# Twelve modulation slabs moved from the convolution mixer into the latent attention, on four column groups of TensorE

### What does this kernel compute?

```python
def second_block(x, c, w_ada, b_ada, norm_g, w_in, sinks, w_out, final_g):
...
    cond = jax.nn.silu(c)                                  # [1, 1024]
    for l in range(DEPTH_2):                               # one layer
        mod = cond @ w_ada[l] + b_ada[l]                   # [1, 3072]
        shift, scale, gate = jnp.split(mod, 3, axis=-1)
        h = rmsnorm_2(x, norm_g[l]) * (1.0 + scale[:, None, :]) + shift[:, None, :]
        proj = h @ w_in[l]
...
        x = x + gate[:, None, :] * y
    return rmsnorm_2(x, final_g)

def mla_attention(h, cos, sin, w_dq_dkv, q_norm_g, w_uq, kv_norm_g, w_ukv, w_o):   # 16 heads, T = 512
...
    q = (rmsnorm(cq, q_norm_g) @ w_uq).reshape(b, t, MLA_HEADS, QK_NOPE + QK_ROPE)
...
        s = jnp.where(kpos[None, :] <= qpos[:, None], s, NEG)
        p = jax.nn.softmax(s, axis=-1).astype(v.dtype)
        return jnp.einsum("bhqk,bkhd->bqhd", p, v)
```

### Which lines change?

The slabs of `ada` leave their place and are interleaved with the query slabs: one per head for heads 1 to 12, behind the scores and queries of the head and ahead of the transposes of the head before. The vector is padded to 32 columns (one of `c_silu` and 31 zeros). The eight matmuls of a slab go to four column groups, two for each, which leave four partial sums on 128 partitions of one bank; the matmul with ones that turns them into columns adds all 128 partitions. With the modulation slabs gone, the first slab of `pc_out` is split right behind the last of `kv0`. The hi and lo buffers now alternate by the count of split slabs (`pair_of`), the query tiles alternate between two banks instead of four, the splits of query slabs move from even to odd heads, and the sum that ends `mod` comes behind the last head.

```diff
+ORDER = []
 for _name, _count in STAGES:
+    if _name == "uq":
+        ORDER += [("uq", 0), ("uq", 1)]
+        for _h in range(1, 13):
+            ORDER += [("uq", _h // 2 + 1)] * (_h % 2 == 0) + [("ada", _h - 1)]
+    elif _name != "ada":
+        ORDER += [(_name, _s) for _s in range(_count)]
...
+def pair_of(n):
+
+    return splits_before(n) % 2
...
+            nc.gpsimd.memset(c_pad[:, :, :], 0.0).then_inc(c_pad_zero, 1)
...
+            nc.gpsimd.tensor_copy(c_pad[:, :, 0:1], c_silu[:, :].rearrange("p (k a) -> p k a", a=1)).then_inc(c_pad_ready, 1)
...
-            def ada_row(u, step=0):
-                n = FIRST["ada"] + u
-                pe.wait_ge(raw_loaded[n % 2], 8 * step + 16 * (n // 2 + 1))
-                w = view(raw[n % 2], DT, 256)
-                for k in range(DT):
-                    m = mm(bank[4 + u % 2][0:1, 0:256], c_silu[:, k:k + 1], w[:, k, :], k == 0, k == DT - 1)
-                m.then_inc(slab_half, 2)
...
+            def ada_row(u):
...
+                n = AT["ada", u]
+                pe.wait_ge(raw_loaded[n % 2], 16 * (n // 2 + 1))
+                if u == 0:
+                    pe.wait_ge(c_pad_ready, 1)
+                else:
+                    pe.wait_ge(ada_copied, u)
+                w = view(raw[n % 2], DT, 256)
+                for step in range(2):
+                    for g in range(4):
+                        k = 2 * g + step
+                        m = mm(ada_rows[32 * g:32 * g + 32, 0:256], c_pad[:, k, :], w[:, k, :], step == 0, step == 1,
+                               tile_position=(0, 32 * g))
+                m.then_inc(slab_half, 2)
+
+            def ada_columns(u):
+
+                pe.wait_ge(ada_copied, u + 1)
+                for j in range(2):
+                    c = 2 * u + j
+                    m = mm(ada_sums[:, c:c + 1], fb[u % 2][:, j * P:(j + 1) * P], ones[:, 0:1], True, True)
+                m.then_inc(ada_cols, 1)
...
                     scores(h)
                     if h % 2 == 0 and h // 2 + 1 < MH // 2:
                         queries(h // 2 + 1)
+                if 2 <= h <= COUNT["ada"] + 1:
+                    ada_columns(h - 2)
+                if 1 <= h <= COUNT["ada"]:
+                    ada_row(h - 1)
                 if h:
                     turn(h - 1)
                     values(h - 1)
+            pe.wait_ge(mod_done, 1)
             linear("mla_o", (lo_lo, 0))
...
-                    if h % 2 == 0 and h // 2 + 2 <= MH // 2:
-                        split(FIRST["uq"] + h // 2 + 2)
+                    if h == 0 or h % 2 and 3 <= h // 2 + 2 <= MH // 2:
+                        split(uq_slab(h // 2 + 2))
...
+                if 1 <= h <= COUNT["ada"]:
+                    u = h - 1
+                    act.wait_ge(slab_half, 2 * (AT["ada", u] + 1))
+                    wait(act, ada_cols, u - 1)
+                    a(fb[u % 2][:, 0:256], ada_rows[:, 0:256], ACT.Copy).then_inc(ada_copied, 1)
```

More of the change, by code:

```diff
@@ L45, with is_ada, uq_slab @@
 SLAB = 2048
[L48 to L52, removed]
-for _name, _count in STAGES:
-    FIRST[_name], COUNT[_name] = NSLAB, _count
-    NSLAB += _count
+STAGES = [("pc_in", 6), ("kv0", 8), ("pc_out", 4), ("wq0", 4), ("wo0", 4), ("up0", 22), ("down0", 12), ("dq", 3),
+          ("ukv", 2), ("uq", 8), ("ada", 12), ("mla_o", 4), ("wq1", 4), ("kv1", 8), ("wo1", 4), ("up1", 22),
+          ("down1", 12), ("w_in", 13), ("w_out", 4)]
+COUNT = dict(STAGES)
+ORDER = []
+for _name, _count in STAGES:
+    if _name == "uq":
[4 more added lines that the diff above has]
+        ORDER += [(_name, _s) for _s in range(_count)]
+AT = {_slab: _n for _n, _slab in enumerate(ORDER)}
+FIRST = {_name: AT[_name, 0] for _name, _ in STAGES}
+NSLAB = len(ORDER)
+def is_ada(n):
+    return ORDER[n][0] == "ada"
+SPLIT_SLABS = [_n for _n in range(NSLAB) if not is_ada(_n)]
 def splits_before(n):
-    return n - min(max(n - FIRST["ada"], 0), COUNT["ada"])
+    return sum(m < n for m in SPLIT_SLABS)
+def pair_of(n):
+    return splits_before(n) % 2
 def slab_columns(n):
-    if 0 <= n - FIRST["uq"] < COUNT["uq"]:
+    stage, s = ORDER[n]
+    if stage == "uq":
         return QL // P * 2 * QKD
-    if n == FIRST["dq"] + 1:
+    if stage == "dq" and s == 1:
         return DT * 160
-    for down in ("down0", "down1"):
-        if 0 <= n - FIRST[down] < COUNT[down] and (n - FIRST[down]) % 3 == 2:
-            return (FT - 16) * 256
-    return SLAB
+    if stage in ("down0", "down1") and s % 3 == 2:
+        return (FT - 16) * 256
+    return SLAB
+def uq_slab(pair):
+    return AT["uq", pair] if pair < COUNT["uq"] else FIRST["mla_o"]
 DQ_SLABS = (1, 2, 0)
 DQ_TILES = (2, 3, 4, 5, 0, 1)
-def is_ada(n):
-    return 0 <= n - FIRST["ada"] < COUNT["ada"]
 POOL_AT = (2, 4, 6, 7)
@@ L243, in build @@
         r_sin = put("rope_sin", [P, T])
+        c_pad = put("c_pad", [P, DT, 32])
         ends.append(here[0])
@@ L299, in build @@
         csilu_done = sem("csilu_done")
+        c_pad_zero = sem("c_pad_zero")
+        c_pad_ready = sem("c_pad_ready")
         ada_copied = sem("ada_copied")
@@ L439, in hold, with uq_bank @@
                 eng.nop(nofuse=True)
+        def uq_bank(h):
+            return bank[(TILE0["uq"] + h % 2) % 4]
+        ada_rows = bank[(TILE0["uq"] + 2) % 4]
+        ada_sums = bank[(TILE0["uq"] + 3) % 4]
         def param(name, i=0):
@@ L709, in _ @@
             squares("mix1")
+            nc.gpsimd.memset(c_pad[:, :, :], 0.0).then_inc(c_pad_zero, 1)
+            pool.wait_ge(c_pad_zero, 1)
+            pool.wait_ge(csilu_done, 1)
+            nc.gpsimd.tensor_copy(c_pad[:, :, 0:1], c_silu[:, :].rearrange("p (k a) -> p k a", a=1)).then_inc(c_pad_ready, 1)
             squares("ckv")
@@ L768, in slab @@
                 pe.wait_ge(lo_done, splits_before(n) + 1 + step)
-                wh, wl = view(w_hi[n % 2], nk, width), view(w_lo[n % 2], nk, width)
+                wh, wl = view(w_hi[pair_of(n)], nk, width), view(w_lo[pair_of(n)], nk, width)
                 for i, (tile, c0, cn) in enumerate(tiles):
@@ L838, in memory @@
                     pe.wait_ge(lo_done, splits_before(n) + 1)
-                    wh, wl = view(w_hi[n % 2], DT, 256), view(w_lo[n % 2], DT, 256)
+                    wh, wl = view(w_hi[pair_of(n)], DT, 256), view(w_lo[pair_of(n)], DT, 256)
                     for j in range(2):
@@ L855, in _ @@
                 mm(o, pw_lo[:, g, :], pooled_hi[:, g, :], False, True).then_inc(pool_out, 1)
-            pe.wait_ge(csilu_done, 1)
-            pe.wait_ge(y_lo, 4)
-            def ada_row(u, step=0):
-                n = FIRST["ada"] + u
-                pe.wait_ge(raw_loaded[n % 2], 8 * step + 16 * (n // 2 + 1))
-                w = view(raw[n % 2], DT, 256)
-                for k in range(DT):
-                    m = mm(bank[4 + u % 2][0:1, 0:256], c_silu[:, k:k + 1], w[:, k, :], k == 0, k == DT - 1)
-                m.then_inc(slab_half, 2)
[L868 to L885, removed]
             for i in range(4):
@@ L956, in ffn @@
                         pe.wait_ge(lo_done, splits_before(n) + 1 + 6 * it)
-                        wh, wl = view(w_hi[n % 2], nk, 256), view(w_lo[n % 2], nk, 256)
+                        wh, wl = view(w_hi[pair_of(n)], nk, 256), view(w_lo[pair_of(n)], nk, 256)
                         for j in range(2):
@@ L988, in _ @@
                 pe.wait_ge(lo_done, splits_before(n) + 1)
-                wh, wl = view(w_hi[n % 2], 2, 1024), view(w_lo[n % 2], 2, 1024)
+                wh, wl = view(w_hi[pair_of(n)], 2, 1024), view(w_lo[pair_of(n)], 2, 1024)
                 for i in range(12):
@@ L1013, in queries @@
             def queries(pair):
-                n = FIRST["uq"] + pair
+                n = AT["uq", pair]
                 pe.wait_ge(lo_done, splits_before(n) + 1)
-                wh, wl = view(w_hi[n % 2], 3, 192), view(w_lo[n % 2], 3, 192)
+                wh, wl = view(w_hi[pair_of(n)], 3, 192), view(w_lo[pair_of(n)], 3, 192)
                 for j in range(2):
-                    slab_tile("uq", n, 2 * pair + j, bank[(TILE0["uq"] + 2 * pair + j) % 4][0:QKD, :], 3,
+                    if pair:
+                        pe.wait_ge(tile_free, TILE0["uq"] + 2 * pair + j - 1)
+                    slab_tile("uq", n, 2 * pair + j, uq_bank(2 * pair + j)[0:QKD, :], 3,
                               lambda k: (wh[:, k, j * QKD:(j + 1) * QKD], wl[:, k, j * QKD:(j + 1) * QKD]),
                               lambda k: (cq_hi[:, k, :], cq_lo[:, k, :]),
-                              ready=(split_lo, SPLIT0["cq"]) if pair + j == 0 else None)
+                              ready=(split_lo, SPLIT0["cq"]) if pair + j == 0 else None, free=pair == 0)
+            def ada_row(u):
[18 more added lines that the diff above has]
+                m.then_inc(ada_cols, 1)
             def lq_place(kind, h, j):
@@ L1232, in split @@
                     return
-                last = n - 2 - (COUNT["ada"] if is_ada(n - 2) else 0)
+                k = splits_before(n)
```

(23 more changed lines are left out.)

### What did one profiled run look like?

How to read it: one execution, slowest core, us unless ns; L and a number is a source line. 1 busy time by engine, 2 the same in 40 slices (tenths; PEclk the granted TensorE clock), 3 DMA queues, 4 the chain that set the end, 5 groups by cost and what they waited for, 6 DMA issues and landing times.

```text
span 2007.5 us, 22255 instructions
## 1 busy us (share of the span) xinstructions
PE 1843.6 (92%) x8470; PEld 1428.0 (71%) x8470; DVE 1106.5 (55%) x1448; ACT 687.0 (34%) x1003; POOL 214.7 (11%) x196
## 2 busy tenths in 40 slices
PE   5988899989999999889899999999999979987788
PEld 4775477778888887555567977788888859864467
DVE  6589754465555324765545544655563473335574
ACT  4221323333333212245433342333331121246562
POOL 1321030110000111133412003000000000000000
PEclk8989999999999999899999999999999989999889
DMA  4244522123233222100112422222223313310001
GB/s 156 84 127 147 167 97 71 47 80 105 84 104 104 94 95 77 33 24 13 63 38 81 135 83 84 78 95 99 85 98 100 102 55 105 101 52 1 0 1 63
DMA packets 156408, 162.12 MB, mean 81 GB/s; under 512 B 2903, under 2 KB 153872, under 8 KB 156336
## 3 DMA queue, kind: packets, MB, share of 16 engines
q1 hardware_dynamic: 155775, 160.44, 24.6%
q0 software_dynamic: 240, 0.53, 0.1%
q10 hardware_dynamic: 320, 0.16, 0.0%
HBM read 158.76 MB, written 2.10 MB: 80 GB/s over the span
## 4 chain that ended last, share of the span: by engine, by line
PE 79%; DVE 11%; issue 4%; ACT 3%; DMA 2%; POOL 1%; DVEq 0%; ACTq 0%; POOLq 0%
PE bank L742 78%; DMA w_raw<-in_w_ada_dram 1%; DVE cv L1617 1%; DVE w_lo L1534 1%; DVE h_lo L1560 1%; ACT sw_p L1227 1%; ACT h_hi L1227 1%; DVE rstd L1552 1%; DVE mla_pT L1937 1%; ACT sb_w L1227 0%; ACT mla_p L1227 0%; PE bank L1046 0%; DVE nmax L1923 0%; DVE sw_p L2038 0%; ACT w_hi L1227 0%
## 5 line engine op out<-in xcount | busy, mean ns | idle before, releaser
L742 PE MATMUL bank<-h_hi,w_hi 128*128 128x512 f32 (+1 forms) x1464 | 581.4, 397 | 45.9 <-DVE h_lo L1534 14.2
L742 PE MATMUL bank<-h_hi,w_lo 128*128 128x512 f32 (+1 forms) x1464 | 573.2, 392 | 0.0
L742 PE MATMUL bank<-h_lo,w_hi 128*128 128x512 f32 (+1 forms) x1464 | 573.1, 391 | 0.0
L1534 DVE TENSOR_TENSOR w_lo<-w_raw,w_hi 128x2048 fp32r<-128x2048 f32 (+2 forms) x144 | 327.2, 2272 | 281.5 <-ACT w_hi L1227 281.0
L1227 ACT ACTIVATE w_hi<-w_raw 128x2048 fp32r<-128x2048 f32 (+2 forms) x144 | 261.0, 1813 | 532.8 <-PE bank L742 527.9
L742 PEld LDWEIGHTS bank<-h_hi,w_hi 128*128 128x128 f32 (+1 forms) x1464 | 276.5, 189 | 123.9 <-issue 38.0
L742 PEld LDWEIGHTS bank<-h_lo,w_hi 128*128 128x128 f32 (+1 forms) x1464 | 277.0, 189 | 57.6 <-issue 1.9
L742 PEld LDWEIGHTS bank<-h_hi,w_lo 128*128 128x128 f32 (+1 forms) x1464 | 276.4, 189 | 58.4
L742 PE MATMUL bank<-g_lo,w_hi 128*128 128x512 f32 x352 | 136.9, 389 | 0.0
L742 PE MATMUL bank<-g_hi,w_lo 128*128 128x512 f32 x352 | 136.9, 389 | 0.0
L742 PE MATMUL bank<-g_hi,w_hi 128*128 128x512 f32 x352 | 136.9, 389 | 0.0
(11 more groups left out here) (313 smaller groups left out, 2511.4 us busy)
## 6 DMA issues: line engine op xcount, KB each, us to landing
w_raw<-in_ffn_w_up_dram SPq DMA_DIRECT2D x44, 1024.0 KB, 5.0
w_raw<-in_xa_wkv_dram SPq DMA_DIRECT2D x16, 1024.0 KB, 5.3
w_raw<-in_ffn_w_down_dram SPq DMA_DIRECT2D x16, 1024.0 KB, 5.2
w_raw<-in_w_in_dram SPq DMA_DIRECT2D x13, 1024.0 KB, 5.2
w_raw<-in_w_ada_dram SPq DMA_DIRECT2D x12, 1024.0 KB, 5.1
w_raw<-in_xa_wq_dram SPq DMA_DIRECT2D x8, 1024.0 KB, 5.1
w_raw<-in_xa_wo_dram SPq DMA_DIRECT2D x8, 1024.0 KB, 5.2
w_raw<-in_pc_w_in_dram SPq DMA_DIRECT2D x6, 1024.0 KB, 5.1
```

Source lines behind the costliest of these rows:

```text
L742: return nc.tensor.matmul(o, w, v, start=start, stop=stop, **kw)
L1534: return tt(lo_, v, hi.bitcast(f32), SUB)
```

### How long did it take before?

| what | before |
|---|---|
| median of 3 runs | 2011.23 us |
| span of the profiled execution | 2007.5 us |
| TensorE busy | 1843.6 us (92%) |
| VectorE busy | 1106.5 us (55%) |
| ScalarE busy | 687.0 us (34%) |
| DMA, mean | 81 GB/s |
| chain that ended last | 79% TensorE, 11% VectorE, 2% DMA |

### What happened to the run time?

Change in run time: +0.81%.

The kernel after takes 2026.58 us, the median of 4 runs (2026.43 to 2028.64), against 2011.81 us for the kernel before in the same comparison: a ratio of 1.0081, 95% interval 1.0062 to 1.0100. It is slower by about 15 us.

The account below looks back on a forecast made before the run. VectorE's convolution was taken to limit the gain at the slabs' old place, and nearly saturated TensorE to set the price in the latent attention: 2011 - 5 + 29 - 7 = 2028 us, range 2008 to 2050.

Parts of the forecast that it names:

- The front gains 5 us: Old place of the slabs beside the convolution: removing them gains 5 us, as VectorE has only 4.6 us idle time left.
- slow start after a pause: Output projection behind the old place of the slabs: TensorE starts it after a long pause, costing perhaps 1 us.
- A row takes 1.8 us, its columns 0.6 us: Latent attention: partial overlap of four column groups gives 1.8 us per row; with columns, 12 x 2.4 = 29 us added.
- 7 us of it falls into waits: Latent attention: waits for probabilities and copied transposes, about 1.2 us per pair of heads, absorb 7 us over six pairs.
- The loads of the slabs hide behind the heads: Latent attention: loading the twelve moved slabs should hide behind the heads; no time was added for it.
- ScalarE's copies fit in its idle time: Latent attention: ScalarE's copies for the moved slabs fit in its idle time there; no time was added.
- A fast case: Latent attention: groups fully side by side add 12 x 1.2 us, 10 us falls into waits; kernel ends near 2009 or 2006 us.

### Why the total was right and three of its terms were not

The prediction was 2028 us, and the kernel takes 2026.58 us. **The main cause:** the twelve slabs were moved from a stretch where VectorE set the end, and they cost almost nothing, into one where TensorE sets it. With the slabs left out of the kernel altogether, it took 0.9987 of the time before (0.9974 to 1.0001): some 2.6 us, at most 5.2 us, is all that their old place could give. In the attention they cost 18.7 us, together with the order of splits that came with them: 154.7 us without them and 173.4 us with them. With the split row run on one column group instead of four the kernel was 28 us longer still, so TensorE's time for these matmuls is what is paid.

Term by term:

- *The front gains 5 us: 6 us, less perhaps 1 us for a slow start after a pause.* The reading was right: VectorE was busy with the convolution beside the slabs and idle for 4.6 us behind it. The slow start was sized too small. The first query tile of the cross attention came 2.4 us earlier in the kernel after (304.9 against 307.3 us), and 0.8, 3.1 and 4.0 us earlier in single executions of three more kernels with the same code up to there. With nothing to do from 200 to 222 us TensorE was granted half its clock, 0.50 against 1.00, and the last sums took 3.80 us. In a kernel that kept it busy with spare matmuls they took 2.00 us, and the query tile came 6.0 us earlier than in the kernel before. From the last tap to that tile it was 77.5 us with the spare matmuls and 79.6 to 83.4 us in the four kernels without them, so the pause cost 2 to 6 us in these traces. By time it is not shown: with the spare matmuls the kernel took 1.0085 of the time before, against 1.0081. The convolution also ended 2.5 us later in the kernel after than before (225.31 against 222.85 us). The first split of the output projection now stands ahead of its end, but that is not shown to be the reason: in the three other kernels, which have the split there too, it ended between 222.40 and 223.13 us.
- *A row takes 1.8 us, its columns 0.6 us.* The row was the largest mis-sized term: two passes on the same column group were thought to hold each other up. Sixteen passes took 1.07 us on four groups and 3.64 us on one, so the overlap is close to fourfold. With 0.5 us for the columns, twelve slabs ask for 12 x 1.5 = 18 us instead of 29 us.
- *7 us of it falls into waits.* This step failed. The wait for the probabilities did shrink, from 7.1 + 2.3 us in the kernel without slabs to 1.9 + 2.2 us, but the wait for the copied transposes grew from 7.4 to 12.1 us; in sum 16.8 us became 16.2 us. In an odd head 0.82 us for the probabilities and 0.37 us for the copy became 1.03 us for the copy. A single wait, at the split of the first slab of the attention's output projection, grew from 2.7 to 4.3 us. What gave it back is a part of the change that the prediction passed over: the splits of the query slabs went from even to odd heads, and there they stand ahead of the scaling on ScalarE and of the copies on VectorE. With these splits moved behind both, and nothing else changed, the wait fell to 3.9 us, the attention to 168.7 us, and the kernel to 1.0048 of the time before. How much of that the move from even to odd heads did by itself no run shows.
- *The loads of the slabs hide behind the heads, and ScalarE's copies fit in its idle time.* Both held: neither is among TensorE's waits in the attention.
- *Not in the sum:* the output projection of the attention now waits 1.5 us until the modulation has been added up. The sum itself takes 0.10 us of that in the chain; VectorE comes to it only behind the last pair of heads. The kernel without the slabs lacks this wait, and no run took it away alone.

So it was luck that the sum held: the errors have opposite signs. The price of rows and columns was 11 us too high, while the gain at the front (some 2.5 us too high), the 7 us of absorbed waits and the missing 1.5 us were all too favourable. With the measured terms it is - 2.4 + 18.7 + 1.5 = 17.8 us between the profiled executions, where 17.5 us was seen (2025.0 - 2007.5; the medians differ by 14.8 us). But 18.7 us is against the kernel without the slabs. Against the kernel before itself the attention grew by 173.4 - 157.0 = 16.4 us, which leaves 2 us of the 17.5 us without a place; the clock of a single execution cannot be told here from other small shifts.

A fast case, with the four groups wholly side by side and 10 us of the work falling into waits, was put at 2009 or 2006 us. Its sum is wrong: 2011 + 12 x 1.2 - 10, less 5 or 6 us at the front, is 2010 or 2009 us. Its first condition nearly came true; the second did not.

### What carries over to other kernels?

Before work is moved out of a stretch where an engine seems to wait on it, look for the other engine that is busy all through that stretch: the gain is bounded by that engine's idle time and not by the length of what is taken out. Here the convolution left VectorE idle for 4.6 us, beside 54 us of slabs, and 2.6 us was gained. Ask too what clock the engine that is left without work will be granted behind the gap. Then price the new place by the engine that sets its pace, and look at what else the move reorders: here the waits that should have taken up the work were filled by splits which had only been shifted to fit the new order of loads. A quick test of both is the kernel without the work.

### What did the runs show of the hardware?

- Four column groups ran nearly side by side though every fp32 matmul is two passes, each with its own weight load: sixteen passes in 1.07 us against 3.64 us on one group. The Trainium skill, TensorEngine Tiling (Array Packing), Key Properties, says that different tiles can load weights and multiply in parallel; the trace agrees, since sixteen loads of 106 to 110 ns, 1.7 us in sum, lie within 0.59 us, at the start of that 1.07 us.
- With no matmul from 200 to 222 us TensorE's granted clock was 0.50 (1.2 of 2.4 GHz), and it stayed there for the next four passes. How soon it rose differed between executions of the same code: the eight passes of the sum of squares behind them took 3.91 us at a clock of 1.00 in the kernel after, and 6.73 us at 0.55 in the kernel without the slabs, whose instructions here are the same.
- Executions differ by more than such effects: the kernel with the splits moved later in the odd heads lost 5.6 us in the first FFN, at a mean clock of 0.97 against 1.00, with nothing in its code there to tell it from the kernel after. A stretch of one trace is compared best with the same stretch at the same granted clock.
